# Router logits from un-normalised rows, chosen and gathered per token tile, in a two-layer decoder trunk

### What does this kernel compute?

```python
def rms_norm(x, g):
    xf = x.astype(jnp.float32)
    y = xf * lax.rsqrt(jnp.mean(xf * xf, axis=-1, keepdims=True) + EPS)
    return (y * g.astype(jnp.float32)).astype(x.dtype)
...
def moe_ffn(hn, router, w_gate, w_up, w_down):
    B, S, D = hn.shape
    t = hn.reshape(B * S, D)
    logits = (t @ router).astype(jnp.float32)
    vals, idx = lax.top_k(logits, TOP_K)
    w = jax.nn.softmax(vals, axis=-1)
    gate = jnp.sum(jax.nn.one_hot(idx, N_EXPERTS, dtype=jnp.float32) * w[..., None], axis=1)
    gate = gate.astype(t.dtype)
    y = jnp.zeros_like(t)
    for e in range(N_EXPERTS):
        y = y + gate[:, e:e + 1] * swiglu(t, w_gate[e], w_up[e], w_down[e])
    return y.reshape(B, S, D)
...
        hn = rms_norm(h, ffn_norm[i])
        if i % 2 == 0:
            h = h + swiglu(hn, ffn_w_gate[j], ffn_w_up[j], ffn_w_down[j])
        else:
            h = h + moe_ffn(hn, moe_router[j], moe_w_gate[j], moe_w_up[j], moe_w_down[j])
    return rms_norm(h, final_norm)
```

### What does the change do?

The router's weights are multiplied by the norm's gain, and the logits are formed in fp32 from the rows before the norm, transposed as they are; a factor per token does not change which two logits are the largest. The softmax of the two takes the factor as the scale of its exponential. The transposes and half of the logits of tile 0 stand inside the output projection. Choice, places and one-hot are formed for each tile, and each tile is gathered when its one-hot is there. Tile 1's rows are multiplied by the gain alone, its one-hot carries the norm's factor, and its rows are scaled inside the first item before they are scattered. The plan stands ahead of the split of the gathered tile, and two chunk splits stand behind it.

```diff
-        rt = sb("rt", [P, KD, 2, E], F32R)
+        rt = sb("rt", [P, KD, E])
+        rt_gain = sb("rt_gain", [P, KD])
...
-                    if (t, kt) == (TT - 1, 2 * n_chunks - 1):
-                        transpose_pe(norm, 4, 0)
+                    if t == TT - 1 and 2 * n_chunks - 1 - kt in inside:
+                        inside[2 * n_chunks - 1 - kt]()
...
+        def raw_transposes(t):
+            for g in range(2):
+                nc.tensor.wait_ge(h_added, 4 * 2 + 2 * t + g + 1)
+                for j in range(4):
+                    col = (4 * g + j) * P
+                    last = nc.tensor.transpose(bank[4 + 2 * t + g][:, j * P:(j + 1) * P], h[:, t, col:col + P],
+                                               ident[:])
+                last.then_inc(raw_transposed, 1)
+        def rawT_act(t):
+            for g in range(2):
+                nc.scalar.wait_ge(raw_transposed, 2 * t + g + 1)
+                nc.scalar.activation(rawT[t][:, 4 * g:4 * g + 4, :], bank4(4 + 2 * t + g), ACT.Copy
+                                     ).then_inc(rawT_copied, 1)
+        def logits(t, g):
...
+            nc.tensor.wait_ge(rawT_copied, 2 * t + g + 1)
+            for k in range(4 * g, 4 * g + 4):
+                last = nc.tensor.matmul(bank[t][:, 0:E], rawT[t][:, k, :], rt[:, k, :],
+                                        start=k == 0, stop=k == KD - 1)
...
+                nc.scalar.dma_start(rt_gain[:], w["ffn_norm"][1:2, :].rearrange("l (k p) -> p (l k)", p=P),
+                                    allow_slow_non_contiguous=True).then_inc(rt_loaded, 16)
...
-                residual_and_norm_dve(2, C_MOE - 1)
+                residual_dve(2, 0, C_MOE - 1)
+                norm_dve(3, 0)
+                residual_dve(2, 1, C_MOE - 1)
...
-                out_proj_pe(C_HGO, 4, hnT, 3, lambda q, t: pe.wait_ge(ohT_lo_ready, 2 * q + 2),
+                out_proj_pe(C_HGO, 4, hnT, {2: lambda: raw_transposes(0), 0: lambda: logits(0, 0)}, lambda q, t: pe.wait_ge(ohT_lo_ready, 2 * q + 2),
...
-                norm_and_transpose_act(3)
+                norm_act(3, 0)
+                rawT_act(0)
+                rawT_act(1)
+                norm_act(3, 1, squares=y_out)
                 split_hi(C_MOE + 1)
-                split_hi(C_MOE + 2)
-                act.wait_ge(diff_ready, 1)
-                nc.scalar.activation(wts[:, :, 0:1], wts[:, :, 0:1], ACT.Exp).then_inc(e2_ready, 1)
...
                     xT_act(0, g, X[g])
-                last_item = last_item_on(act)
+                split_hi(C_MOE + 2)
+                act.wait_ge(diff_ready, 1)
+                for t in range(TT):
+                    nc.scalar.activation(wts[:, t, 0:1], wts[:, t, 0:1], ACT.Exp, scale=rstd[:, t:t + 1]
+                                         ).then_inc(e2_ready, 1)
...
+                        if i_is_first and k in (7, 8):
+                            part = slice((k - 7) * HALF, (k - 6) * HALF)
+                            nc.scalar.activation(hn[:, 1, part], hn[:, 1, part], ACT.Copy, scale=rstd[:, 1:2]
+                                                 ).then_inc(rows_scaled, 1)
...
+                choose(0)
+                for n in range(2):
+                    part = slice(n * HALF, (n + 1) * HALF)
+                    nc.vector.tensor_tensor(hn[:, 1, part], h[:, 1, part], gain[:, 1, part], ALU.mult
+                                            ).then_inc(hn_ready, 1)
+                place(0)
+                nc.vector.tensor_scalar(onehot[:, 0, :], iota_1[:], slot[:, 0, 0:1], None, ALU.is_equal
+                                        ).then_inc(onehot_ready, 1)
+                dve.wait_ge(sq_done, 3 * TT + 2)
+                nc.vector.tensor_tensor(ss[:, 2:3], ss[:, 2:3], ss[:, 3:4], ALU.add).then_inc(ms_ready, 1)
+                choose(1)
+                dve.wait_ge(rms_ready, 3 * TT + 2)
+                dve_link(nc.vector.reciprocal(rstd[:, 1:2], rms[:, 1:2]))
+                place(1)
+                nc.vector.tensor_scalar(onehot[:, 1, :], iota_1[:], slot[:, 1, 0:1], rstd[:, 1:2],
+                                        ALU.is_equal, ALU.mult).then_inc(onehot_ready, 1)
...
-                onehot_of(0, 0, 1)
-                split_lo(C_MOE + 1)
...
                 xT_dve(0, 0, X[0])
+                split_lo(C_MOE + 1)
+                xT_dve(0, 1, X[1])
                 split_lo(C_MOE + 2)
-                xT_dve(0, 1, X[1])
...
-                logits(0, 0)
                 logits(0, 1)
-                transpose_pe(3, 4, 1)
+                raw_transposes(1)
                 logits(1, 0)
-                logits(1, 1).then_inc(logits_done, 1)
                 pe.wait_ge(chosen_ready, 1)
...
+                nc.tensor.matmul(bank[2][:, 0:E], before[:], chosen[:, 0, :], start=True, stop=True
+                                 ).then_inc(places_done, 1)
+                nc.tensor.matmul(bank[6][:, 0:E], ones[:], chosen[:, 0, :], start=True, stop=False)
+                nc.tensor.matmul(bank[3][:, 0:E], ones[:], chosen[:, 0, :], start=True, stop=False)
+                logits(1, 1)
...
+                pe.wait_ge(onehot_ready, 1)
+                gather(0, 0)
+                pe.wait_ge(chosen_ready, 2)
+                nc.tensor.matmul(bank[6][:, 0:E], before[:], chosen[:, 1, :], start=False, stop=True
+                                 ).then_inc(places_done, 1)
+                gather(0, 1)
+                nc.tensor.matmul(bank[3][:, 0:E], ones[:], chosen[:, 1, :], start=False, stop=True
+                                 ).then_inc(counts_done, 1)
+                pe.wait_ge(onehot_ready, TT)
+                for g in range(2):
+                    gather(1, g)
```

More of the change, by code:

```diff
@@ L147, in trunk @@
         x_loaded = [sem("x_loaded0"), sem("x_loaded1")]
-        rt_loaded, rt_hi_ready, rt_lo_ready = sem("rt_loaded"), sem("rt_hi_ready"), sem("rt_lo_ready")
+        rt_loaded, rt_ready = sem("rt_loaded"), sem("rt_ready")
+        raw_transposed, rawT_copied, logits_done = sem("raw_transposed"), sem("rawT_copied"), sem("logits_done")
         gain_loaded = [sem("gain_loaded0"), sem("gain_loaded1")]
@@ L283, in warm_sqrt, with norm_act @@
             nc.scalar.activation(warm[:, 1:2], warm[:, 0:1], ACT.Sqrt)
-        def norm_act(k, t, here=None):
+        def norm_act(k, t, here=None, squares=None):
             for n in range(2):
@@ L293, in norm_act @@
                 part = slice(n * HALF, (n + 1) * HALF)
-                last = nc.scalar.activation(hn[:, t, part], h[:, t, part], ACT.Square,
+                last = nc.scalar.activation(hn[:, t, part] if squares is None else squares[:, part],
+                                            h[:, t, part], ACT.Square,
                                             accum_out=ss[:, 2 * t + n:2 * t + n + 1])
@@ L352, in transposed, with out_proj_pe @@
             nc.tensor.wait_ge(nT_lo_ready, 4 * k + 2 * t + g + 1)
-        def out_proj_pe(c0, n_chunks, src, norm, before=None, between=None):
+        def out_proj_pe(c0, n_chunks, src, inside, before=None, between=None):
             def products(q, t):
@@ L405, in first_block_pe @@
                         last.then_inc(chunk_used, 1)
+        rawT = []
+        def raw_transposes(t):
[12 more added lines that the diff above has]
+        def logits(t, g):
+            if t == 0 and g == 0:
+                nc.tensor.wait_ge(rt_ready, 1)
+            nc.tensor.wait_ge(rawT_copied, 2 * t + g + 1)
+            for k in range(4 * g, 4 * g + 4):
+                last = nc.tensor.matmul(bank[t][:, 0:E], rawT[t][:, k, :], rt[:, k, :],
+                                        start=k == 0, stop=k == KD - 1)
+            if g == 1:
+                last.then_inc(logits_done, 1)
         def residual_dve(stage, t, c_last):
@@ L995, in _ @@
                 pe.wait_ge(masked, HEADS)
-                out_proj_pe(C_O, N_O, hnT, 1, o_here)
+                out_proj_pe(C_O, N_O, hnT, {0: lambda: transpose_pe(1, 4, 0)}, o_here)
         ph = ExitStack()
@@ L1033, in _ @@
                 norm_and_transpose_act(1, C_FFN + 1)
-                act.wait_ge(rt_loaded, 16)
-                nc.scalar.activation(rt[:, :, 0, :], rt_raw[:], ACT.Copy).then_inc(rt_hi_ready, 1)
                 split_hi(C_FFN + 2)
@@ L1066, in _ @@
                 split_lo(C_FFN + 2)
-                dve.wait_ge(rt_hi_ready, 1)
-                nc.vector.tensor_tensor(rt[:, :, 1, :], rt_raw[:], rt[:, :, 0, :].bitcast(F32), ALU.subtract
-                                        ).then_inc(rt_lo_ready, 1)
+                dve.wait_ge(rt_loaded, 32)
+                nc.vector.tensor_tensor(rt[:], rt_raw[:], rt_gain[:, :].unsqueeze(2).broadcast_to([P, KD, E]),
+                                        ALU.mult).then_inc(rt_ready, 1)
                 def hid_dve(b):
@@ L1142, in rows_here @@
                         pe.wait_ge(hidT_lo_ready, TT * (q // 2 + 1))
-                out_proj_pe(C_DOWN, 2 * FB, (hidT_hi, hidT_lo), 2, rows_here,
```

(83 more changed lines are left out.)

### Where does the old version spend its time?

One profiled execution on the slowest core, in us unless ns is written; L12 is line 12 of the kernel. 1 busy time (PEld: TensorE's weight loads), 2 busy tenths in 40 slices (PEclk: granted clock), 3 DMA queues, 4 the chain that ended last, 5 costly groups with the idle time before them and its releaser, 6 DMA issues.

```text
span 1493.5 us, 18372 instructions
## 1 busy us (share of the span) xinstructions
PE 1453.8 (97%) x6972; PEld 1209.2 (81%) x6972; DVE 1154.9 (77%) x939; ACT 986.6 (66%) x902; POOL 32.0 (2%) x74
## 2 busy tenths in 40 slices
PE   6889999999999999999999999999999999999997
PEld 6757888888897788888888888888888888888886
DVE  5575555544585578889888888888888888888997
ACT  5665444434565467777777777777777777777775
POOL 0000000000000030000000000000000000001000
PEclk9999999999999989999999999999999999999999
DMA  8313888555653269999999999999999999999993
GB/s 344 113 57 126 253 272 267 181 196 184 189 180 113 99 245 410 384 373 398 381 355 397 391 367 387 391 369 394 380 372 388 387 376 375 391 377 373 409 390 136
DMA packets 141409, 454.44 MB, mean 304 GB/s; under 512 B 10768, under 2 KB 11152, under 8 KB 141072
## 3 DMA queue, kind: packets, MB, share of 16 engines
q1 hardware_dynamic: 137232, 446.43, 80.8%
q0 software_dynamic: 1152, 4.19, 0.7%
q10 hardware_dynamic: 2944, 2.70, 0.5%
HBM read 438.61 MB, written 14.68 MB: 304 GB/s over the span
## 4 chain that ended last, share of the span: by engine, by line
PE 91%; DVE 5%; ACT 1%; issue 1%; DMA 0%; ACTq 0%; DVEq 0%
PE bank L253 28%; PE bank L255 28%; PE bank L254 28%; DVE w_lo L218 2%; PE bank L2093 2%; ACT w_hi L211 0%; DVE cqv L792 0%; PE bank L2050 0%; PE bank L1534 0%; PE bank L1120 0%; PE bank L1514 0%; DVE hnT_lo L345 0%; PE bank L2038 0%; DVE hn L319 0%; PE bank L1529 0%
## 5 line engine op out<-in xcount | busy, mean ns | idle before, releaser
L218 DVE TENSOR_TENSOR w_lo<-w_raw,w_hi 128x2048 fp32r<-128x2048 f32 (+1 forms) x407 | 931.3, 2289 | 231.4 <-ACT w_hi L211 230.7
L211 ACT ACTIVATE w_hi<-w_raw 128x2048 fp32r<-128x2048 f32 (+1 forms) x407 | 778.7, 1914 | 323.4 <-PE bank L255 319.2
L253 PE MATMUL bank<-w_hi,xT_hi 128*128 128x512 f32 x896 | 351.3, 392 | 0.4 <-DVE w_lo L218 0.4
L255 PE MATMUL bank<-w_hi,xT_lo 128*128 128x512 f32 x896 | 349.0, 389 | 0.0
L254 PE MATMUL bank<-w_lo,xT_hi 128*128 128x512 f32 x896 | 348.7, 389 | 0.0
L253 PEld LDWEIGHTS bank<-w_hi,xT_hi 128*128 128x128 f32 x896 | 168.2, 188 | 35.4 <-DVE w_lo L218 1.5
L255 PEld LDWEIGHTS bank<-w_hi,xT_lo 128*128 128x128 f32 x896 | 168.2, 188 | 35.3
L254 PEld LDWEIGHTS bank<-w_lo,xT_hi 128*128 128x128 f32 x896 | 168.3, 188 | 34.0
L253 PE MATMUL bank<-w_hi,hT_hi 128*128 128x512 f32 x448 | 176.4, 394 | 0.0
L255 PE MATMUL bank<-w_hi,hT_lo 128*128 128x512 f32 x448 | 174.7, 390 | 0.0
L254 PE MATMUL bank<-w_lo,hT_hi 128*128 128x512 f32 x448 | 174.5, 389 | 0.0
(11 more groups left out here) (296 smaller groups left out, 1200.7 us busy)
## 6 DMA issues: line engine op xcount, KB each, us to landing
w_raw<-in_moe_w_gate SPq DMA_DIRECT2D x112, 1024.0 KB, 7.1
w_raw<-in_moe_w_up SPq DMA_DIRECT2D x112, 1024.0 KB, 7.2
w_raw<-in_moe_w_down SPq DMA_DIRECT2D x112, 1024.0 KB, 6.8
w_raw<-in_hgrn_w_in SPq DMA_DIRECT2D x16, 1024.0 KB, 5.3
w_raw<-in_ffn_w_gate SPq DMA_DIRECT2D x14, 1024.0 KB, 7.1
w_raw<-in_ffn_w_up SPq DMA_DIRECT2D x14, 1024.0 KB, 7.4
w_raw<-in_ffn_w_down SPq DMA_DIRECT2D x14, 1024.0 KB, 4.9
routed<-zero SPq DMA_DIRECT2D x11, 512.0 KB, 9.8
```

Source lines behind the costliest of these rows:

```text
L211: nc.scalar.activation(w_hi[:, c % SPLIT, 0:n], w_raw[:, c % RAW, 0:n], ACT.Copy).then_inc(hi_ready, 1)
L218: nc.vector.tensor_tensor(w_lo[:, c % SPLIT, 0:n], w_raw[:, c % RAW, 0:n], w_hi[:, c % SPLIT, 0:n].bitcast(F32), ALU.subtract).then_inc(lo ...
L253: nc.tensor.matmul(o, a[0], b[0], start=start, stop=False)
L255: return nc.tensor.matmul(o, a[1], b[0], start=False, stop=stop)
```

### How fast was the old version?

| | us |
|---|---|
| time, median of 3 runs | 1498.9 |
| lowest and highest run | 1498.25, 1500.97 |
| profiled execution, own time | 1495.29 |
| its span | 1493.5 |
| TensorE matmul busy | 1453.8 (97%) |
| VectorE busy | 1154.9 (77%) |
| ScalarE busy | 986.6 (66%) |
| last product of the mixer's output projection starts | 514.86 |
| first expert product starts | 534.35 |

### What did the forecast say?

TensorE at full clock was taken as the bound, except in the 19.3 us routing chain; weighing 7 us gained against about 2.5 us, less a little for the gains' load, gave 4.8 us: 1494.1 us, range 1490.6 to 1498.3.

### What happened to the run time?

New time over old: 0.9961, so close to no change.

Over eight runs of each, the changed kernel takes 1492.51 us (1491.06 to 1495.83) and the kernel before 1499.14 us (1497.13 to 1500.97). The ratio is 0.9961, with a 95% interval of 0.9950 to 0.9973: 5.8 us faster, between 4.0 and 7.5 us.

What follows compares the result with a forecast made beforehand.

Steps and rivals of the forecast that it cites:

- Transposes of tile 1 without the wait for the norm: Between projection and first expert product: tile 1's transposes no longer wait for its norm, about 2 us less TensorE idle.
- Half of tile 0's logits inside the projection: Output projection: takes half of tile 0's logits and ends about 0.9 us later; fp32 logits save no passes.
- Choice, place and gather per tile: Routing: tile 0's choice, about 1.2 us, and half of the gather, about 3 us, run beside tile 1's logits.
- full clock with 7 us gained: Routing stretch at full clock: first expert product 7.8 us earlier, fourth chunk delayed about 0.8 us, 7 us gained.
- a clock that falls as before with 2.5 us gained: Routing stretch with small matmuls at half rate: first expert product at about 531 us, about 2.5 us gained.
- The rival, that the gain is only the clock: Follow-up rival, no chance given: TensorE kept busy keeps its clock, making the kernel before about 5 us faster.
- The strongest way to the other side: Half clock through routing into first expert chunks, weight splits late: all given back, 1501 us; chance of slower 0.06.
- The later exponential and the gates: Behind the first expert product: later exponential, two activations and gates delay the fourth chunk by about 0.8 us.
- The slow load of the gain at the start: Kernel start: slow load of the gains, for which a little was to be taken off the gain.
- The gain lasts: After the routing: later work is one pace of TensorE, so the gain should last to the end.

### Why was the prediction right in the sum, and where a step missed?

The forecast was 1494.1 us, 4.8 us faster, between 1490.6 and 1498.3 us; measured were 1492.51 us and a gain of 5.8 us (4.0 to 7.5). The stretch that the change acts on, from VectorE's split of the projection's last weight chunk to the first expert product, took 28.68 us before and 23.44 us after in the first trace, 5.24 us less. The main cause of the outcome is idle time of TensorE taken out of the routing chain. Between the last product of the projection and the first expert product TensorE was idle for 4.45 us before and for 0.88 us after, 3.6 of the 5.24 us. The other 1.7 us are matmuls that ran at a higher granted clock: the mean was 0.65 over 19.26 us before and 0.74 over 13.07 us after, which is 13.5 and 6.8 us at the lower of two levels, 1.2 GHz. The kernel before with eight and three extra products in TensorE's idle time had 7.0 us at that level, and a stretch of 26.83 us. So at about equal clock the shorter chain is worth 3.4 us. The kernel before as it is was traced once; whether 13.5 us at the lower level is usual for it is not shown.

- **Transposes of tile 1 without the wait for the norm.** Foreseen: about 2 us less idle. The wait of 1.97 us is gone; the transposes start the moment the logits ahead of them are issued. As a term of the sum it was sized too high. With choice, places and gather taken for both tiles together again and the rest of the change kept, the stretch was 25.97 us, 2.7 us shorter than before, but idle time was only 1.0 us less (3.43 in place of 4.45 us), because TensorE then waited 2.67 us for the choice, where it had waited 1.75 us. The rest of the 2.7 us is clock: 6.9 us at the lower level.
- **Half of tile 0's logits inside the projection.** Foreseen: 0.9 us of delay, and no matmuls saved. They took 0.95 us there at full clock, and there are 32 records of logits in either kernel.
- **Choice, place and gather per tile.** The prediction had tile 0's choice, 1.2 us, and its half of the gather, about 3 us, run beside tile 1's logits. For the gather this step missed: TensorE runs in order, and the gather of tile 0 started at 527.34 us, behind the last logits. What it fills is the wait for tile 1's choice, and tile 0's choice (522.52 to 523.58 us) is hidden behind the transposes and logits of tile 1. The size came out smaller than the 4.2 us of the two terms: with the part per tile undone the stretch was 2.53 us longer, all of it idle time of TensorE, and some 0.5 us of that came from steps of tile 1's norm which that run put ahead of the choice.
- **The clock.** Two cases were weighed, full clock with 7 us gained, and a clock that falls as before with 2.5 us gained. Neither came. The clock fell, but TensorE was at the lower level for half as long as before, 6.8 in place of 13.5 us, and 3.5 us in a second trace of the same kernel, whose stretch was 6.65 us shorter than before. A case in between, with less time at the lower level, was not weighed. By the Trainium skill (TensorE: Matmul & The Clock Gate, Part 1) the number of matmuls at half clock at a kernel's start varies from run to run of one kernel. The two traces agree, though in the middle of the kernel: 6.8 against 3.5 us, and stretches of 23.44 against 22.03 us.
- **The sum.** The 4.8 us are the middle of 7 and 2.5 us, and nothing was in fact taken off for the load of the gain. At full clock the named steps give 2 + 1.2 + 3 - 0.9 = 5.3 us of the 7.8 us by which the first product was to come earlier; the rest has no term. Two steps too large, a clock between the two cases and a middle taken between them came near the measured gain, and that is in part luck.
- **The rival, that the gain is only the clock.** With eight and three extra products in TensorE's idle time the kernel before had a stretch 1.85 us shorter, with about as little time at the lower level as the changed kernel (7.0 and 6.8 us), and a ratio of 0.9997 (0.9985 to 1.0008). So filled idle time and the clock alone do not bring the gain; the order of the chain does.
- **The strongest way to the other side, half clock into the expert chunks and late weight splits, 1501 us.** It did not come. In the first trace the clock was at its full level again (1.00) from 531.2 us to the first expert product at 534.19 us, and late splits cost 0.35 us.
- **The later exponential and the gates.** Foreseen: 0.8 us of delay at the fourth chunk. Measured: a wait of 0.35 us, and 0.4 us lost by 700 us. With one split of a weight chunk put ahead of the item plan again that wait is gone, but the last wait ahead of the first product grows from 0.79 to 1.55 us and the stretch from 23.44 to 24.16 us.
- **The slow load of the gain at the start.** Foreseen: a small loss. It has 1,024 packets of 4 bytes and lands 16.6 us after its issue, and nothing waits for it: with the load moved behind the start the kernel took 1493.21 us, the changed kernel on the same chip 1491.16 us.
- **The gain lasts.** The lead of 4.83 us at 700 us was 4.80 us where the last expert's output is rounded, at 1481 us. In the second trace of the changed kernel 6.65 us of the stretch had become 5.1 us there, so what a faster clock gives in the stretch is in part lost behind it.

The spans of the first two traces, 1493.8 and 1493.5 us, look like no gain because the changed kernel came to the routing 5.08 us late. The change is not needed for that. The windows show the start in the kernel before, then in the changed kernel:

```profile
30.00:60.00 30.00, 25.21 (x159) 22.19 (x158) 22.03 (x45) 16.82 (x30) 3.60 (x1) 1.00 0.49 173
60.00:100.00 40.00, 33.73 (x195) 23.69 (x193) 26.56 (x89) 30.92 (x91) 0.00 (x0) 1.00 0.16 53
```

```profile
30.00:60.00 30.00, 25.04 (x123) 21.97 (x124) 19.87 (x41) 13.97 (x25) 3.60 (x1) 0.83 0.51 182
60.00:100.00 40.00, 34.95 (x205) 25.91 (x203) 23.57 (x75) 29.69 (x84) 0.00 (x0) 0.96 0.16 53
```

Either kernel can have either start. The kernel before with 8 and 3 extra products, whose start is that of the kernel before, had 0.83 and 0.91 and reached the split at 510.14 us; the changed kernel with one split put ahead again, whose start is that of the changed kernel, had 1.00 and reached it at 505.47 us:

```profile
30.00:60.00 30.00, 24.76 (x120) 21.31 (x121) 20.13 (x42) 13.61 (x24) 3.61 (x1) 0.83 0.50 177
60.00:100.00 40.00, 35.19 (x201) 26.27 (x200) 22.18 (x71) 28.73 (x79) 0.00 (x0) 0.91 0.15 50
```

```profile
30.00:60.00 30.00, 25.21 (x159) 22.21 (x158) 22.05 (x44) 16.88 (x30) 3.60 (x1) 1.00 0.51 184
60.00:100.00 40.00, 33.66 (x194) 23.65 (x193) 26.55 (x89) 30.86 (x91) 0.00 (x0) 1.00 0.16 53
```

The lag of the first trace arises there: a split of VectorE that starts at 118.01 us in the kernel before starts at 123.10 us in the changed one. What decides the start of one execution, and whether the change makes a slow one more likely, stays open.

### What carries over to other kernels?

Where a serial chain of small steps stands between two dense stages, work one tile at a time and put the next tile's matmuls into the first tile's vector steps; what that is worth is the idle time of the bounding engine in that stretch, and can be read off its busy time by windows. Read the granted clock beside it, and compare stretches with as much time at the lower level: of 5.24 us here, 3.4 us were the chain. A factor per row that does not change a decision (here a norm ahead of a choice of the two largest) can be taken off the path and applied later. When the expected gain is smaller than the spread of single executions, compare traces from an instruction that both kernels share, and trust medians for the whole.

### What did the runs show of the hardware that was not expected?

TensorE was busy without a gap here, and its clock fell all the same. In the changed kernel, these three windows follow each other:

```profile
515.00:521.00 6.00, 6.00 (x36) 5.18 (x35) 2.05 (x5) 2.35 (x7) 2.01 (x10) 1.00 0.39 152
521.00:523.40 2.40, 2.31 (x19) 1.77 (x17) 1.96 (x7) 0.65 (x2) 0.00 (x0) 1.00 0.00 0
523.40:531.20 7.80, 7.80 (x40) 7.80 (x41) 3.49 (x16) 3.86 (x7) 0.00 (x0) 0.56 0.01 2
```

Ahead of the fall it had run dense products of 512 columns, then 2.3 us of logits of 8 columns and transposes, with 0.09 us of idle time. It then ran 7.80 of 7.80 us busy at a mean clock of 0.56, nearly all at the lower level of 1.2 GHz, until within the gather. Transposes and narrow logits both stand ahead of the fall; no run here separates them.

Filling the idle time with products of 512 columns did not prevent the fall: with eight of them behind the logits the clock fell while they ran (3.29 of 3.29 us busy, 0.55), after 1.8 us of logits of 16 columns. It did go with less time at the lower level, about 3.3 and 7.0 us in the two kernels with extra products against 13.5 us without. When the clock falls also differs between executions of one kernel, by some 3 us here, which was worth 1.4 us in the stretch and 0.3 us at the end of the last expert.

The other point is the start of the kernel. Between 30 and 123 us one execution lost 5.1 us against another that ran there at full clock (0.83 against 1.00 from 30 to 60 us, 0.96 against 1.00 from 60 to 100 us), which is as large as the whole effect of this change.
